# T2 of a Strassen-Winograd weight sum made by VectorE in place instead of by an adding transfer

### What does this kernel compute?

```python
D_MODEL = 2048
SEQ = 256
DEPTH = 2
D_FF = -(-8 * D_MODEL // (3 * 256)) * 256        # 5632

def swiglu(h, w_gate, w_up, w_down):
    return (jax.nn.silu(h @ w_gate) * (h @ w_up)) @ w_down
...
    h = h + swiglu(rmsnorm(h, ffn_norm_g[i]), ffn_w_gate[i], ffn_w_up[i], ffn_w_down[i])
```

### What does the change do?

Q6 is no longer made by an adding transfer of u1 onto g0 + u0. VectorE adds the raw slot of Q3 (u1) to the raw slot of Q5 in place, 128x2048 float32, right after it has made `w_lo` of Q5 and ahead of `w_lo` of D0. The adding transfer that makes Q7 writes over Q3's slot, so it now waits for this sum and not for `w_lo` of Q3. ScalarE's copy for Q6 waits for the sum. Per chunk one 1 MB transfer goes and one VectorE instruction comes, 20 times in the kernel.

```diff
--- before.py
+++ after.py
@@ -102,6 +102,7 @@
 
 
 
+
 Q1, Q3, Q5, D0, D1, Q6, D2, Q7, D3, Q2, Q4, G3, U3, R1, R2, R3, R4 = range(17)
 DOWN = (D0, D1, D2, D3)
 ORDER = (Q1, R1, Q3, Q5, D0, R2, D1, Q6, D2, Q7, Q2, R3, D3, Q4, R4, G3, U3)
@@ -157,7 +158,7 @@
 
 def f_sum(q):
 
-    return F_FIRST <= q < F_LAST and f_part(q) in (Q5, Q6, Q4, Q7)
+    return F_FIRST <= q < F_LAST and f_part(q) in (Q5, Q4, Q7)
 
 
 def ring_slot(l, slot):
@@ -167,7 +168,7 @@
 
 def f_loads(q):
 
-    return not (F_FIRST <= q < F_LAST and f_part(q) in (R2, R3, R4))
+    return not (F_FIRST <= q < F_LAST and f_part(q) in (Q6, R2, R3, R4))
 
 
 F_RAW_SLOTS = RING + 1
@@ -399,6 +400,7 @@
         mixed = sem("mixed")
         b2_in = sem("b2_in")
         t_sum = sem("t_sum")
+        t2_sum_done = sem("t2_sum_done")
         t1_hi_done = sem("t1_hi_done")
         s2_sum_done = sem("s2_sum_done")
         s2_hi_done = sem("s2_hi_done")
@@ -716,11 +718,14 @@
 
                 def add(c, p):
                     q = f_pos(c, p)
-                    wait_f_lo(pool, l, f_before(q, f_raw))
+                    if p == Q7:
+                        pool.wait_ge(t2_sum_done, chunk_no(l, c) + 1)
+                    else:
+                        wait_f_lo(pool, l, f_before(q, f_raw))
                     pool.dma_start(f_raw_tile(l, q).rearrange("p (k n) -> p k n", k=GK), w_of(l, p, c),
                                    accum_op=ALU.add).then_inc(f_added[f_raw(q)], 16)
                 for c in range(1, FC):
-                    for p in (Q5, Q7, Q6, Q4):
+                    for p in (Q5, Q7, Q4):
                         add(c, p)
             weight_sums(0)
 
@@ -918,7 +923,8 @@
 
             def f_hi(l, q):
                 landed = 16 * (F_LAYER[f_raw(q), f_sum(q)] * l + F_LOADED[q])
-                act.wait_ge(f_added[f_raw(q)] if f_sum(q) else f_in[f_raw(q)], landed)
+                if f_loads(q):
+                    act.wait_ge(f_added[f_raw(q)] if f_sum(q) else f_in[f_raw(q)], landed)
                 before = f_before(q, f_w)
                 if before is not None:
                     wait_f_used(act, l, before)
@@ -996,6 +1002,10 @@
                     act.wait_ge(t_sum, 4 * chunk_no(l, c) + 4)
                     w_free(q)
                     act.activation(f_w_tile(w_hi, l, q)[:, 0:PAIR], f_raw_tile(l, q)[:, 0:PAIR], ACT.Copy).then_inc(f_hi_done, 1)
+
+                def q6_hi(c):
+                    act.wait_ge(t2_sum_done, chunk_no(l, c) + 1)
+                    f_hi(l, f_pos(c, Q6))
 
                 def q1_out(c):
                     wait_f_used(act, l, f_pos(c, R1))
@@ -1034,7 +1044,8 @@
                     if c == 1:
                         t1_hi(c)
                     t2_hi(c)
-                    parts_hi(c, D1, Q6)
+                    parts_hi(c, D1)
+                    q6_hi(c)
                     if c < FC - 1:
                         parts_hi(c, D2)
                         q5_out(c)
@@ -1581,6 +1592,12 @@
                     dve.tensor_tensor(f_w_tile(w_lo, l, q)[:, 0:PAIR], f_raw_tile(l, q)[:, 0:PAIR],
                                       hi32(f_w_tile(w_hi, l, q)[:, 0:PAIR]), ALU.subtract).then_inc(f_lo_done, 1)
 
+                def t2_sum(c):
+
+                    x, q = f_raw_tile(l, f_pos(c, Q5)), f_pos(c, Q5)
+                    wait_f_lo(dve, l, q)
+                    dve.tensor_tensor(x, x, f_raw_tile(l, f_pos(c, Q3)), ALU.add).then_inc(t2_sum_done, 1)
+
                 def mix_q1_q6(c):
                     n = chunk_no(l, c)
                     wait_f_used(dve, l, f_pos(c, Q6))
@@ -1615,6 +1632,7 @@
                 up_mul(0)
                 parts_lo(1, Q5)
                 for c in range(1, FC):
+                    t2_sum(c)
                     parts_lo(c, D0)
                     if c == 1:
                         hidden(c - 1)
```

### Where does the old version spend its time?

The page is one execution under the profiler, slowest core; times in us unless marked ns, Lnnn a source line. Parts: engine busy times, 40 slices in busy tenths (PEclk is TensorE's granted clock), DMA queues, the critical chain, the costliest instruction groups (busy, mean ns, idle before and its releaser), DMA issues.

```text
span 1991.4 us, 25085 instructions
## 1 busy us (share of the span) xinstructions
PE 1953.9 (98%) x9934; PEld 1668.7 (84%) x9934; DVE 1619.2 (81%) x1777; ACT 1145.6 (58%) x1145; POOL 227.6 (11%) x196
## 2 busy tenths in 40 slices
PE   8999899999999999999999999999999999999998
PEld 7999788888888888888888998888888888888886
DVE  7999996988888888888876775588888888888885
ACT  5898744555556555555544654355555555555553
POOL 0555300000011000110010000000010000101002
PEclk9999999999999999999999999999999999999999
DMA  8999464899998999889845444559989999999983
GB/s 277 257 259 237 145 216 144 242 268 280 255 233 242 261 278 261 226 240 262 259 146 149 125 142 174 190 174 291 240 216 270 263 279 238 239 255 258 277 211 127
DMA packets 253830, 453.37 MB, mean 228 GB/s; under 512 B 18708, under 2 KB 60444, under 8 KB 251420
## 3 DMA queue, kind: packets, MB, share of 16 engines
q1 hardware_dynamic: 207968, 349.73, 50.4%
q0 software_dynamic: 44256, 98.57, 28.8%
q10 hardware_dynamic: 1500, 3.61, 0.5%
HBM read 435.10 MB, written 2.10 MB: 220 GB/s over the span
## 4 chain that ended last, share of the span: by engine, by line
PE 86%; DMA 7%; DVE 3%; ACT 2%; issue 1%; SPq 0%; POOL 0%; ACTq 0%; DVEq 0%; POOLq 0%
PE ps L1812 83%; DMA raw<-in_conv_w_pw_dram 4%; DMA w_lo<-raw 3%; DVE ps L1311 1%; PE ps L2053 1%; ACT w_lo L775 1%; PE ps L2307 0%; PE ps L2308 0%; PE ps L2288 0%; DMA resid<-in_x_dram 0%; DVE w_lo L1188 0%; SPq L560 0%; PE ps L1862 0%; POOL scratch L711 0%; PE ps L1851 0%
## 5 line engine op out<-in xcount | busy, mean ns | idle before, releaser
L1193 DVE TENSOR_TENSOR w_lo<-raw,w_hi 128x2048 fp32r<-128x2048 f32 x224 | 509.1, 2289 | 146.6 <-ACT w_hi L927 146.5
L927 ACT ACTIVATE w_hi<-raw 128x2048 fp32r<-128x2048 f32 x224 | 426.1, 1916 | 345.0 <-PE ps L1812 219.5
L1812 PE MATMUL ps<-w_hi,x_hi 128*128 128x512 f32 x1168 | 455.7, 390 | 1.6 <-DVE x_lo L1220 0.9
L1812 PE MATMUL ps<-w_hi,x_lo 128*128 128x512 f32 x1168 | 454.5, 389 | 0.0
L1812 PE MATMUL ps<-w_lo,x_hi 128*128 128x512 f32 x1168 | 454.4, 389 | 0.0
L1812 PE MATMUL ps<-w_hi,a_hi 128*128 128x512 f32 (+1 forms) x768 | 292.4, 381 | 0.1
L1812 PE MATMUL ps<-w_hi,a_lo 128*128 128x512 f32 (+1 forms) x768 | 292.0, 380 | 0.0
L1812 PE MATMUL ps<-w_lo,a_hi 128*128 128x512 f32 (+1 forms) x768 | 292.0, 380 | 0.0
L1812 PEld LDWEIGHTS ps<-w_hi,x_hi 128*128 128x128 f32 x1168 | 219.3, 188 | 48.6 <-DVE x_lo L1220 1.4
L1812 PEld LDWEIGHTS ps<-w_hi,x_lo 128*128 128x128 f32 x1168 | 219.2, 188 | 45.6
L1812 PEld LDWEIGHTS ps<-w_lo,x_hi 128*128 128x128 f32 x1168 | 219.3, 188 | 45.1
(11 more groups left out here) (242 smaller groups left out, 2996.8 us busy)
## 6 DMA issues: line engine op xcount, KB each, us to landing
raw<-in_ffn_w_down_dram SPq DMA_DIRECT2D x66, 1024.0 KB, 8.3
raw<-in_ffn_w_up_dram POOLq DMA_DIRECT2D x60, 1024.0 KB, 8.8
raw<-in_ffn_w_gate_dram SPq DMA_DIRECT2D x50, 1024.0 KB, 6.7
raw<-in_ffn_w_up_dram SPq DMA_DIRECT2D x48, 1024.0 KB, 6.6
row_bc<-in_ffn_w_gate_dram SPq DMA_DIRECT2D x38, 1024.0 KB, 5.9
raw<-in_conv_w_pw_dram SPq DMA_DIRECT2D x64, 512.0 KB
row_bc<-in_ffn_w_down_dram SPq DMA_DIRECT2D x22, 1024.0 KB, 6.1
b<-in_ffn_w_up_dram SPq DMA_DIRECT2D x40, 512.0 KB, 5.6
```

Of the source, the lines that this page charges most:

```text
L927: act.activation(f_w_tile(w_hi, l, q), f_raw_tile(l, q), ACT.Copy).then_inc(f_hi_done, 1)
L1193: dve.tensor_tensor(f_w_tile(w_lo, l, q), f_raw_tile(l, q), hi32(f_w_tile(w_hi, l, q)), ALU.subtract).then_inc(f_lo_done, 1)
L1812: ins = pe.matmul(dst, lhsT, rhs, start=first and n == 0, stop=last and n == len(pairs) - 1, skip_group_check=skip)
```

### What were the times without the change?

| | before |
|---|---|
| median of 3 runs | 1997.46 us (1991.52 to 1998.03) |
| the profiled execution | 1993.2 us, span in the trace 1991.4 us |
| TensorE busy | 1953.9 us, 98% |
| VectorE busy | 1619.2 us, 81% |
| ScalarE busy | 1145.6 us, 58% |
| GpSimd busy | 227.6 us, 11% |
| moved by DMA | 453.37 MB, mean 228 GB/s |
| chain that ended last | PE 86%, DMA 7%, DVE 3%, ACT 2% |

### What was predicted before the run?

TensorE was taken to bound the SwiGLU blocks; waits of 1.1 to 1.8 us per chunk, less 0.5 to 1 us back, left about 0.7 us over 18 chunks: 1997.5 + 12.6, about 2010 us, range 1991 to 2026.

### Faster or slower?

Change in run time: +1.7%.

| | before | changed | ratio |
|---|---|---|---|
| median | 1995.01 us (1991.52 to 1998.03, 6 runs) | 2026.43 us (2023.16 to 2033.50, 6 runs) | 1.0170, 95% interval 1.0157 to 1.0183 |
| the profiled execution | 1993.2 us, span 1991.4 us | 2032.85 us, span 2031.0 us | |

The change made the kernel slower by 31.4 us. The time lies just above the range that was given (1991 to 2026), and the loss is two and a half times the 12.6 us that were forecast. From the page of the changed kernel: busy time and share by engine, the adding transfers' queue, and the engines and first lines of the chain that ended last.

What follows compares the result with a forecast made beforehand.

Steps and rivals of the forecast that it cites:

- What bounds the blocks: In the SwiGLU blocks TensorE is busy for all 57 us of a stretch, so the removed transfer by itself gives nothing.
- The wait and its place: Ahead of D0's products, 2.25 us of new VectorE work against 1.15 us margin: 1.1 to 1.8 us per chunk, 20 to 32 us.
- what comes back: Ahead of Q5's low part, a DMA backlog drains and Q5 may land 0.5 to 1 us sooner per chunk.
- the first chunk of each block: There a_lo comes sooner, so the chunk is spared the wait; eighteen chunks were counted.
- The way to the other side: Q5 lands 2 us sooner, the sum fits VectorE's idle time, matmuls run closer: 1990 us; chance of faster 0.10.
- The rival of load: Posed for the moved-sum run: the extra VectorE operation or its SBUF traffic costs time anywhere, 2020 us or more; no chance given.

### Why was the prediction wrong?

**The main cause.** TensorE bounds these blocks, and D0, the first products with the down weights in a chunk, needs `a_lo`, the low parts of the hidden block. The new sum, 2.29 us on VectorE, stands in a stretch without gaps that leads from the weight sum Q5 up to `a_lo`, and `a_lo` had only 0 to 1.5 us to spare. TensorE waits for it once in each of the 20 chunks, 25.3 us as listed and 30.1 us more than before when the restart of the matmuls is counted, of 31.4 us measured. With the sum moved behind `a_lo`, all else alike, the kernel took 1995.7 us; with the old transfers kept and an operation of the same length put at that place it took 2027.8 us, for 2026.4 us of the change itself.

**What bounds the blocks: right.** TensorE was at work for all of the stretch looked at, and the prediction said that a transfer less gives nothing by itself. With the transfer alone taken out, and no sum in its place, the ratio to the kernel before was 0.9998 (0.9987 to 1.0009).

**The wait and its place: right.** The prediction named the last step before D0's products, `a_lo`, set its margin (the time from its end to the start of those products) of 1.15 us in one chunk against 2.25 us of new work, and found a wait of 1.1 to 1.8 us per chunk, 20 to 32 us in all. The measured loss, 31.4 us, is at the upper end of that sum.

**The term that was mis-sized: what comes back.** The prediction took about half of the loss off again, 0.5 to 1 us per chunk, and came to 12.6 us. The argument was that at 94% DMA share the transfers stood in a backlog, seen in VectorE's idle time ahead of Q5 growing from 2.25 to 2.83 us within two chunks, and that Q5's adding transfer would land sooner with one transfer fewer. It measured as zero. The DMA share fell from 0.92 to 0.80 and the idle time stayed: over the 18 chunks that the prediction counted, its mean is 2.41 us before, 2.40 us after, and 2.36 us with the transfer alone taken out. Over all ten chunks of the first block before, it is 2.36, 2.68, 2.25, 2.52, 2.83, 2.32, 2.15, 2.31, 3.47 and 2.31 us: it does not grow. The prediction read two values, two chunks apart, as a trend.

Neither did Q5's adding transfer stand in a queue behind the removed one. That one landed at most 11.3 us after its issue, and in the kernel before it was issued at 505.70 and the next chunk's Q5 only at 554.80, when VectorE had finished `w_lo` of Q1, the part that held the same raw slot:

```profile
505.70 1.28 POOL L720 DMA_DIRECT2D raw<-in_ffn_w_up_dram  x1 [4.63 <-DVE w_lo L1193]
...
554.80 1.30 POOL L720 DMA_DIRECT2D raw<-in_ffn_w_up_dram  x1 [31.57 <-DVE w_lo L1193]
```

From there it reached ScalarE 8.8 us later (563.56), and in the changed kernel 8.6 us after its issue (501.91 to 510.52).

**Two smaller errors with the same sign.** The margin was counted from the end of the first `a_lo` operation. In the changed kernel, where TensorE does wait, its product starts 0.83 us after that operation starts and not at its end, 0.68 us after: some 0.15 us per chunk that the sum did not have. And the first chunk of each block, where `a_lo` comes sooner, was held to be spared. Its margin before was about 1.5 us, still less than 2.3, and both lost about 0.5 us.

**The way to the other side: did not come.** The prediction's 1990 us needed Q5 to land 2 us sooner and the matmuls to run closer with lighter traffic. With the transfer alone taken out Q5's adding transfer took 8.7 us to land, as before, and TensorE did 2641 matmuls in 590 us, for 2639 before.

**The rival of load.** A loss from VectorE's work as such, wherever it stands, is ruled out by the moved sum: the same work behind `a_lo` took 1995.7 us. Half of the sum at the old place cost 11.5 us (interval 9 to 16.5), which leans the same way and does not rule out the 15.7 us of a proportional cost.

### What carries over to other kernels?

An engine at 81% of the kernel, or 85% in the blocks in question (499 of 590 us), is not free at every point. Before an operation is moved to it, walk its queue from the place of insertion to the next gap, and compare the length with the margin of each thing in between that the bounding engine needs; the same operation cost 31 us at one place in the queue and about 3 us some 6 us further on. A relief that is expected in return (a lighter DMA load) is counted only if the wait it shortens is shown to hang on that load, and a trend is read over all repetitions of the loop, not from two of them.

### What did the runs show of the hardware?

An adding transfer takes about twice the DMA time of a plain one. On the page before, the queue of adding transfers moved 98.57 MB in 28.8% of the engines' span and the main queue 349.73 MB in 50.4%, 0.29% and 0.14% per MB. A packet of 2048 bytes took 194 ns in the one and 92 ns in the other on the mean. Taking out 20.97 MB of adding transfers took 6.6 points of share (28.8 to 22.2). The Trainium skill, "Collectives: The Full Stack", section "The bandwidth ceiling: the fold count and why AG ≠ RS ≠ AR", says that the add in a DMA engine needs two source reads for one write, for a collective; this trace agrees with a ratio of about 2.0 for transfers of one core.

It also takes long to land, with the DMA engines at 0.92 of their time or at 0.80. The 80 adding transfers of 1 MB in these blocks took 8.4 to 11.3 us before, median 9.2, and the 60 of the changed kernel 8.5 to 11.6 us, median 9.4. Plain transfers of 1 MB had medians of 5.9 to 8.3 us before. The Trainium skill, "DMA: Bandwidth & Descriptors", section "Anatomy of one DMA — SWDGE (gpsimd) path", gives 2.0 us plus bytes over 436 GB/s for a transfer issued from GpSimd and says nothing there of one that adds; by it 1 MB would be an estimated 4.4 us. These adding transfers took twice that, beside other traffic; none was measured alone.

A stall of TensorE costs more than its listed wait. In the chunk shown the listed wait was 1.11 us, and the matmuls lost 1.27 us between starts and 0.08 us more at the next one.
